# A hybrid decoder step on eight cores: the attention layer's twenty weight chunks go to TensorE whole, in fp32

## What was changed

The twenty chunks from the keys' first to the output's last are never split. TensorE reads each from its raw slot as the fp32 operand of one matmul, and the other operand (`hkv`, `hq`, `o1`) is one fp32 tile in place of two fp32r ones. Such a raw slot is free for the next transfer when TensorE has used the chunk (`used`). The remaining chunks are numbered anew for the split slots. The keys are read from one place in PSUM in place of two halves that are added. The keep-warm matmuls have half the columns, in fp32.

```diff
+WHOLE_CHUNKS = tuple(range(N_K1, N_FIN1))
+SPLIT_CHUNKS = [c for c in range(N_ALL) if c not in WHOLE_CHUNKS]
...
-        o_hi, o_lo = place("o_hi", [KT, N1], F32R), place("o_lo", [KT, N1], F32R)
-        hq = place("hq", [2, KT, N1], F32R)
-        hkv = place("hkv", [2, KT, NL], F32R, x2g_at)
+        o1 = place("o1", [KT, N1])
+        hq = place("hq", [KT, N1])
+        hkv = place("hkv", [KT, NL], F32, x2g_at)
...
+        def split_number(c):
+
+            return c - sum(w < c for w in WHOLE_CHUNKS)
+
         def split_of(c):
 
             if c < N_MORE:
                 return w_hi[:, c % SPLIT, :], w_lo[:, c % SPLIT, :]
-            slot = (c - N_MORE) % SPLIT2
+            slot = (split_number(c) - N_MORE) % SPLIT2
             return (hi2[:, slot, :], lo2[:, slot, :]) if slot < MORE_SPLIT else (w_hi[:, slot - MORE_SPLIT, :], w_lo[:, slot - MORE_SPLIT, :])
 
         def lo_ready(c):
 
             by_pool = sum(p <= c for p in POOL_CHUNKS)
-            return (pool_lo_done, by_pool) if c in POOL_CHUNKS else (lo_done, c + 1 - by_pool)
+            return (pool_lo_done, by_pool) if c in POOL_CHUNKS else (lo_done, split_number(c) + 1 - by_pool)
+
+        def raw_free(c):
+
+            return (used, c + 1) if c in WHOLE_CHUNKS else lo_ready(c)
 
         def slot_free(c):
 
             if c < N_MORE:
                 return max(c - SPLIT + 1, 0)
-            if c < N_MORE + SPLIT2:
-                return 0 if c < N_MORE + MORE_SPLIT else N_MORE
-            return c - SPLIT2 + 1
+            i = split_number(c)
+            if i < N_MORE + SPLIT2:
+                return 0 if i < N_MORE + MORE_SPLIT else N_MORE
+            return SPLIT_CHUNKS[i - SPLIT2] + 1
 
         def split_until(c):
 
             n, limit = c + 1, c + SPLIT + max(c - N_MORE + 2, 0) // 2
-            while n < min(N_ALL, limit) and slot_free(n) <= c:
+            while n < min(N_ALL, limit) and slot_free(n) <= c and not c <= n - RAW2 < N_FIN1:
                 n += 1
             return n
...
-                    sp.wait_ge(*lo_ready(i - RAW2))
+                    sp.wait_ge(*raw_free(i - RAW2))
...
+                if n in WHOLE_CHUNKS:
+                    return
...
-                copy(hkv[:, 0, m, :], x2[:, m, :], scale=g_col(G_KV, m)).then_inc(h_hi_done, 1)
+                copy(hkv[:, m, :], x2[:, m, :], scale=g_col(G_KV, m)).then_inc(h_done, 1)
                 square(1, m)
-                copy(hq[:, 0, m, :], x2[:, m, 0:N1], scale=g_col(G_ATT, m)).then_inc(h_hi_done, 1)
+                copy(hq[:, m, :], x2[:, m, 0:N1], scale=g_col(G_ATT, m)).then_inc(h_done, 1)
...
-                copy(k1[:, x, :], halves(x, NL)[:, 1, :]).then_inc(k1_b, 1)
...
-            split_before(N_O1 + 1)
             query_root(0)
-            split_before(N_O1 + 2)
             query_rows(1)
             query_root(1)
             S.activation(table_warm, eps, ACT.Exp)
             query_columns(0)
-            split_before(N_O1 + 4)
...
+                copy(o1[:, at, 0:OWN], ps[:, PV_BANKS[u], 0:256].rearrange("p (j q) -> p j q", j=GROUP))
+                copy(o1[:, at, OWN:N1], ps[:, PV_BANKS[u], PVS_AT:PVS_AT + 16].rearrange("p (j t) -> p j t", j=GROUP)).then_inc(oatt_done, 1)
...
-            split_before(N_O1 + 7)
+            split_before(N_FIN1 + 2)
...
+            def whole_ready(c):
+
+                pe.wait_ge(*raw_of(c)[1:])
...
-                    chunk_ready(N_K1 + x)
+                    whole_ready(N_K1 + x)
                 if x == 0:
-                    pe.wait_ge(h_lo_done, 2 * k + 1)
+                    pe.wait_ge(h_done, 2 * k + 1)
                 elif k == 0:
                     by_tokens(KT - 1).then_inc(x2t_mm, 1)
-                last = wide(halves(x, NL), tile(N_K1 + x, k), hkv[:, :, k, :], k == 0, k == KT - 1)
+                last = pe.matmul(ps[:, x, 0:NL], raw_of(N_K1 + x)[0][:, P * k:P * k + P], hkv[:, k, :], start=(k == 0), stop=(k == KT - 1))
...
+                some = hkv[:, :, :].rearrange("p k t -> p (k t)")
                 for _ in range(n):
-                    pe.matmul(halves(bank, NL), hkv[:, 0, 0, 0:P], hkv[:, :, 0, :], start=True, stop=True)
+                    pe.matmul(ps[:, bank, 0:NL // 2], some[:, 0:P], some[:, 0:NL // 2], start=True, stop=True)
...
-                        w = tuple(part[:, 512 * (k % 2):512 * (k % 2) + 512] for part in split_of(c))
-                        last = three(ps[0:N1, Q_BANKS[half], :], (hq[:, 0, k, :], hq[:, 1, k, :]), w, k == 0, k == KT - 1)
+                            pe.wait_ge(h_done, 2 * k + 2)
+                        w = raw_of(c)[0][:, 512 * (k % 2):512 * (k % 2) + 512]
+                        last = pe.matmul(ps[0:N1, Q_BANKS[half], :], hq[:, k, :], w, start=(k == 0), stop=(k == KT - 1))
...
-                w = tuple(part[:, i:i + 2 * P] for part in split_of(c))
+                    whole_ready(c)
+                w = raw_of(c)[0][:, i:i + 2 * P]
                 for bank, n, cols in ((2, N1, slice(0, N1)), (3, HALO, slice(N1, NL))):
-                    last = three(ps[0:n, bank, 0:2 * P], (hkv[:, 0, k, cols], hkv[:, 1, k, cols]), w, k == 0, k == KT - 1)
+                    last = pe.matmul(ps[0:n, bank, 0:2 * P], hkv[:, k, cols], w, start=(k == 0), stop=(k == KT - 1))
...
-                    pe.wait_ge(oatt_lo, k // GROUP + 1)
+                    pe.wait_ge(oatt_done, k // GROUP + 1)
                 if half == 0:
-                    chunk_ready(c)
+                    whole_ready(c)
...
-                last = by_token(WO_BANKS[half], (o_hi[:, k, :], o_lo[:, k, :]), c, 512 * half, k == 0, k == KT - 1)
+                last = pe.matmul(ps[0:N1, WO_BANKS[half], :], o1[:, k, :], raw_of(c)[0][:, 512 * half:512 * half + 512], start=(k == 0), stop=(k == KT - 1))
...
-                dve.wait_ge(h_hi_done, 2 * m + 1)
-                stt(hkv[:, 1, m, :], x2[:, m, :], g_col(G_KV, m), hkv[:, 0, m, :].bitcast(F32), ALU.mult, ALU.subtract).then_inc(h_lo_done, 1)
-                dve.wait_ge(h_hi_done, 2 * m + 2)
-                stt(hq[:, 1, m, :], x2[:, m, 0:N1], g_col(G_ATT, m), hq[:, 0, m, :].bitcast(F32), ALU.mult, ALU.subtract).then_inc(h_lo_done, 1)
...
-                last = tt(k1[:, x, :], k1[:, x, :], halves(x, NL)[:, 0, :], ALU.add)
...
-            tt(k1[:, :, :], k1[:, :, :], over(rstd2[:, :], 2), ALU.mult).then_inc(k1_raw, 2)
+            dve.wait_ge(used, N_K1 + 2)
+            tt(k1[:, :, :], ps[:, 0:2, 0:NL], over(rstd2[:, :], 2), ALU.mult).then_inc(k1_raw, 2)
...
-            for u in range(2):
-                dve.wait_ge(oatt_done, u + 1)
-                at = slice(u * GROUP, u * GROUP + GROUP)
-                tt(o_lo[:, at, 0:OWN], ps[:, PV_BANKS[u], 0:256].rearrange("p (j q) -> p j q", j=GROUP), o_hi[:, at, 0:OWN].bitcast(F32), ALU.subtract)
-                src = ps[:, PV_BANKS[u], PVS_AT:PVS_AT + 16].rearrange("p (j t) -> p j t", j=GROUP)
-                tt(o_lo[:, at, OWN:N1], src, o_hi[:, at, OWN:N1].bitcast(F32), ALU.subtract).then_inc(oatt_lo, 1)
-                if u == 0:
-                    split_before(N_O1 + 7)
...
```

More of the change, by code:

```diff
@@ L340, in build @@
         layer1_in, s1_sums = sem("layer1_in"), sem("s1_sums")
-        h_hi_done, h_lo_done, tok_rstd_done = sem("h_hi_done"), sem("h_lo_done"), sem("tok_rstd_done")
-        k1_b, k1_raw, v1_done, k1_sq, k1_sum, k1_sqrt, k1_done = (sem("k1_b"), sem("k1_raw"), sem("v1_done"), sem("k1_sq"), sem("k1_sum"),
+        h_done, tok_rstd_done = sem("h_done"), sem("tok_rstd_done")
+        k1_raw, v1_done, k1_sq, k1_sum, k1_sqrt, k1_done = (sem("k1_raw"), sem("v1_done"), sem("k1_sq"), sem("k1_sum"),
                                                                   sem("k1_sqrt"), sem("k1_done"))
@@ L348, in build @@
         s1_mm, s1_max, s1_exp, s1_prob, pt_mm, pt_done = sem("s1_mm"), sem("s1_max"), sem("s1_exp"), sem("s1_prob"), sem("pt_mm"), sem("pt_done")
-        pv_mm, oatt_done, oatt_lo, xa_done, xa_root = sem("pv_mm"), sem("oatt_done"), sem("oatt_lo"), sem("xa_done"), sem("xa_root")
+        pv_mm, oatt_done, xa_done, xa_root = sem("pv_mm"), sem("oatt_done"), sem("xa_done"), sem("xa_root")
         wo_mm, xa_rstd_done, h1_mm, h1_hi_done, h1_lo_done = sem("wo_mm"), sem("xa_rstd_done"), sem("h1_mm"), sem("h1_hi_done"), sem("h1_lo_done")
@@ L801, in _ @@
             ahead(N_K1)
-            for x in range(2):
-                act.wait_ge(used, N_K1 + x + 1)
-                copy(k1[:, x, :], halves(x, NL)[:, 1, :]).then_inc(k1_b, 1)
             act.wait_ge(stat_mm, 2)
@@ L870, in attended @@
                 at = slice(u * GROUP, u * GROUP + GROUP)
-                copy(o_hi[:, at, 0:OWN], ps[:, PV_BANKS[u], 0:256].rearrange("p (j q) -> p j q", j=GROUP))
-                copy(o_hi[:, at, OWN:N1], ps[:, PV_BANKS[u], PVS_AT:PVS_AT + 16].rearrange("p (j t) -> p j t", j=GROUP)).then_inc(oatt_done, 1)
+                copy(o1[:, at, 0:OWN], ps[:, PV_BANKS[u], 0:256].rearrange("p (j q) -> p j q", j=GROUP))
```

(14 more changed lines are left out.)

## The computation

```python
def _shared_kv(x, pos, ln_kv, w_kv, k_norm):
    kv = _rms(x, ln_kv) @ w_kv                       # 1024 x 512
    k, v = kv[..., :256], kv[..., 256:]              # 4 heads of 64 each
    return _rope(_rms(k, k_norm), pos), v

def _window_layer(x, pos, kk, vv, mask, ln, w_q, q_norm, sink, w_o, banded):
    q = (_rms(x, ln) @ w_q).reshape(B, L, 16, 64)    # 1024 x 1024
    q = _rope(_rms(q, q_norm), pos)
    o = _sink_attend(q, kk, vv, mask, sink)          # softmax over 128-token window and a sink
    return o.reshape(B, L, 1024) @ w_o               # 1024 x 1024

x = x + _window_layer(...)
x = x + (silu(a) * b) @ w_ffn_out[1]                 # a, b = halves of _rms(x) @ w_ffn_in[1], 2816 wide
```

## The kernel as it stood

| | |
|---|---|
| time of the profiled execution | 626.19 us |
| span of the slowest core, core 0 (cores 614.7 to 624.6 us) | 624.6 us |
| mean granted TensorE clock of core 0 | 0.974 |
| busy over the span: TensorE, VectorE, ScalarE | 94%, 74%, 57% |
| chain that ended last: PE, DMA, DVE, issue, ACT | 67%, 11%, 9%, 5%, 5% |
| 480 to 490 us: PE busy, clock, DMA share | 6.85 us, 1.00, 0.28 |
| 500 to 510 us: PE busy, clock, DMA share | 8.16 us, 0.99, 0.32 |
| 510 to 520 us: PE busy, clock, DMA share | 8.98 us, 1.00, 0.83 |
| 520 to 530 us: PE busy, clock, DMA share | 9.47 us, 1.00, 0.73 |
| 530 to 540 us: PE busy, clock, DMA share | 9.66 us, 1.00, 0.99 |
| 540 to 560 us: PE busy, clock, DMA share | 20.00 us, 1.00, 1.00 |
| 560 to 626 us: PE busy, clock, DMA share | 57.24 us, 0.95, 0.79 |

### Profiler output for the unedited kernel

One profiled execution on the slowest core, in us unless ns is written; L12 is line 12 of the kernel. 1 busy time (PEld: TensorE's weight loads), 2 busy tenths in 40 slices (PEclk: granted clock), 3 DMA queues, 4 the chain that ended last, 5 costly groups with the idle time before them and its releaser, 6 DMA issues.

```text
span 624.6 us, 11837 instructions; the slowest of 8 cores (614.7 to 624.6 us)
## 1 busy us (share of the span) xinstructions
PE 588.5 (94%) x3870; PEld 522.9 (84%) x3870; DVE 460.1 (74%) x679; ACT 359.1 (57%) x569; POOL 128.8 (21%) x141
## 2 busy tenths in 40 slices
PE   7779999999999999998899999999999889999896
PEld 6779998999999989997899999999996665566553
DVE  4578557677758776776889877767779667998784
ACT  5535134435544445555587766656565677987772
POOL 0063031402150222023434555421010100000000
PEclk9979999999999999997899999999999699999989
DMA  8975144553554162463899966737665357999992
GB/s 237 328 226 169 34 119 148 175 168 95 177 194 169 47 210 83 134 205 102 267 334 343 300 242 217 237 117 256 198 218 189 109 166 220 297 341 344 302 353 84
DMA packets 36739, 127.31 MB, mean 204 GB/s; under 512 B 4233, under 2 KB 6302, under 8 KB 36680
## 3 DMA queue, kind: packets, MB, share of 16 engines
q1 hardware_dynamic: 33056, 117.23, 57.9%
q0 software_dynamic: 2272, 8.23, 4.1%
q10 hardware_dynamic: 1352, 1.11, 0.7%
HBM read 123.77 MB, written 3.03 MB: 203 GB/s over the span
## 4 chain that ended last, share of the span: by engine, by line
PE 67%; DMA 11%; DVE 9%; issue 5%; ACT 5%; POOL 1%; SPq 0%; DVEq 0%; ACTq 0%; POOLq 0%
PE ps L958 23%; PE ps L959 12%; PE ps L951 6%; DMA raw<-in_w 6%; PE ps L953 6%; PE ps L952 6%; PE ps L960 3%; DMA row_raw<-in_xrow 2%; PE ps L992 2%; PE ps L993 2%; DVE w_lo L1411 2%; ACT w_hi L601 2%; DVE lo L1411 2%; DMA w_raw<-in_wr 2%; PE ps L1013 1%
## 5 line engine op out<-in xcount | busy, mean ns | idle before, releaser
L1411 DVE TENSOR_TENSOR w_lo<-w_raw,w_hi 128x1024 fp32r<-128x1024 f32 x82 | 104.5, 1278 | 24.3 <-ACT w_hi L601 23.9
L601 ACT ACTIVATE w_hi<-w_raw 128x1024 fp32r<-128x1024 f32 x83 | 87.0, 1054 | 32.1 <-PE ps L993 12.0
L1411 DVE TENSOR_TENSOR lo<-raw,hi 128x1024 fp32r<-128x1024 f32 x67 | 81.0, 1221 | 10.2 <-ACT hi L601 9.4
L601 ACT ACTIVATE hi<-raw 128x1024 fp32r<-128x1024 f32 x67 | 69.6, 1054 | 7.4 <-DMA raw<-in_w 4.6
L958 PE MATMUL ps<-x2g,hi 128*128 128x392 f32 x182 | 54.4, 361 | 0.0
L1411 DVE TENSOR_TENSOR w_lo<-raw,w_hi 128x1024 fp32r<-128x1024 f32 x38 | 45.8, 1221 | 7.3 <-ACT w_hi L601 7.0
L959 PE MATMUL ps<-x2g,lo 128*128 128x196 f32 x208 | 48.8, 255 | 0.0
L601 ACT ACTIVATE w_hi<-raw 128x1024 fp32r<-128x1024 f32 x38 | 39.4, 1052 | 6.8 <-DMA raw<-in_w 6.2
L958 PE MATMUL ps<-x2g,w_hi 128*128 128x392 f32 x126 | 39.0, 370 | 0.4 <-DVE x2g L1415 0.4
L959 PEld LDWEIGHTS ps<-x2g,lo 128*128 128x128 f32 x208 | 39.3, 190 | 0.0
L1411 DVE TENSOR_TENSOR lo<-w_raw,hi 128x1024 fp32r<-128x1024 f32 x28 | 33.7, 1223 | 7.4 <-ACT hi L601 7.0
(11 more groups left out here) (385 smaller groups left out, 1780.2 us busy)
## 6 DMA issues: line engine op xcount, KB each, us to landing
raw<-in_w SPq DMA_DIRECT2D x105, 512.0 KB, 7.4
w_raw<-in_wr SPq DMA_DIRECT2D x64, 512.0 KB, 3.8
w_raw<-in_w SPq DMA_DIRECT2D x47, 512.0 KB, 5.4
row_raw<-in_xrow SPq DMA_DIRECT2D x4, 512.0 KB, 11.3
s<-in_state POOLq DMA_DIRECT2D x4, 512.0 KB, 5.4
out_st_s<-s POOLq DMA_DIRECT2D x4, 512.0 KB, 5.0
dec<-in_dec POOLq DMA_DIRECT2D x4, 384.0 KB, 4.4
x_raw<-in_x SPq DMA_DIRECT2D x4, 320.0 KB, 7.8
```

The lines of the kernel that those rows point to most:

```text
L601: copy = lambda out, src, **kw: S.activation(out, src, ACT.Copy, **kw)
L1411: tt = lambda out, a, b, op: V.tensor_tensor(out, a, b, op)
```

## A guess before measuring

TensorE and the softmax's steps were taken to set the order around attention, with the weight stream behind. Start of the second SwiGLU within 2 us, stream 1.5 to 3 us behind, sum about +1 us: 626 us, 8 in 10 between 617 and 634.

## Timing with the edit

New time over old: 1.0103, so slower.

The changed kernel takes 631.32 us (median of 4 runs, 630.87 to 631.75) against 624.79 us, a ratio of 1.0103 with a 95% interval of 1.0088 to 1.0118: 6.5 us slower. The forecast was 626 us.

The account below looks back on a forecast made before the run.

Parts of the forecast that it names:

- The lowered clock would vanish: TensorE's half clock at 490 to 500 us, ahead of the output projection, may vanish, worth up to 3 us.
- the balance before the SwiGLU: TensorE's added work against the waits, splits and half clock removed: second SwiGLU starts within 2 us of before.
- TensorE's work grows by about 5 us: Attention layer: queries and output projection pay about 1.6 to 2.5 us each, values and keys 1 to 1.5 together.
- waits of 1.3 us for the value chunks' lower parts go: TensorE no longer waits for the two value chunks' lower parts, about 1.3 us off the path.
- Splits and waits leave the path between values and output: Before 489.19 us the gap shrinks from 3.7 to about 1.5 us; attended output's and first tile's lower parts save 0.5 each.
- The weight stream falls behind by one or two chunks: Held raw slots let two SwiGLU chunks, not about six, land before the output projection; the saturated part loses 1.5 to 3 us.
- Gains and losses ahead of the weight stream are hidden by it: In the second SwiGLU, the saturated weight stream hides gains and losses made before it; the sum is about +1 us.

## Afterwards

### Why the prediction was right in its range and wrong in its sum

The forecast was 626 us within 617 to 634; measured were 631.3. Direction and range held; the size did not, 1 us foreseen and 6.5 measured. The kernel is slower because TensorE's stages of the attention layer became 3.8 us longer and the second SwiGLU 2.0 us, and because the full clock between values and output, which was to pay for it, did not come on the cores that end the launch. That missing clock is the main cause of the miss: it was counted as up to 3 us of gain, and getting it was worth about 4.

- **The lowered clock would vanish (up to 3 us, counted in the balance before the SwiGLU): failed, and this is the main cause.** The changed kernel needs 16.9 us from the last value matmul to the output projection's first at full clock (1.00) and 20.0 to 21.3 us on the cores where the granted clock falls to 0.50 there. That happened on four of eight cores in one profiled execution and on six of eight in another, and the launch ends with its slowest core. With four keep-warm matmuls added in that stretch, and nothing else, all eight cores took 16.9 us and the ratio to the kernel before fell from 1.0103 (1.0110 on a second chip) to 1.0041 (on a third): about 4 of the 6.5 us. The kernel before loses the clock there too (19.1 to 21.5 us on seven of eight cores, 17.9 on the eighth); so the change did not add a fall of the clock, it failed to earn what would have paid for its costs.
- **TensorE's work grows by about 5 us, and waits of 1.3 us for the value chunks' lower parts go: the difference was right, 3.7 against 3.8 us, by luck.** Both terms were too small. A 512-column product takes 0.86 us in fp32 (6.87 us for eight), not about 0.8, against 0.69 us in three passes; TensorE's busy time rose by 3.1 us in queries and values, 2.6 in the output projection and 0.7 in the keys, 6.4 together. Its idle time fell by 1.5 us in queries and values and by 1.1 in the output projection, where the forecast counted none. Nor was it the dropped splits that ended these waits: with the fp32 matmuls and all splits kept, the two stages took the same 21.7 and 16.2 us. Net, queries and values went from 20.1 to 21.7 us, the output projection from 14.7 to 16.2, the keys from 5.4 to about 6.1. The Trainium skill, "FP8 and Floating Point Precision", section "TensorE Precision Notes", has true fp32 go through the array in four passes. The traces come near it: 0.86 us beside four times the 0.23 us of one fp32r pass, 0.92.
- **Splits and waits leave the path between values and output, some 2.7 us: too large.** On cores at full clock that stretch went from 17.9 to 16.9 us, 1.0 us. The wait for ScalarE did shrink as foreseen: the first keep-warm matmuls start 1.6 us after the values in place of 3.5. But the next thing that TensorE needs, the turned queries from VectorE, came 4.0 us after the values in place of 4.6, so most of it became another wait, of 0.86 us. With the fp32 matmuls and all splits kept, the stretch took 17.3 us; so leaving out the splits and the lower parts is worth 0.4 us there.
- **The weight stream falls behind by one or two chunks, 1.5 to 3 us: right, though the count was low.** At the second SwiGLU's first matmul 58.2 chunks were still to come in place of 54.5, so 3.7 behind; 10 us later it was 52.7 against 50.4, so 2.3. From there the SwiGLU took 98.9 us in place of 96.9. Holding the raw slots until use, in the kernel before with all its splits, gave just this (58.2 chunks, 99.2 us) and 1.0015 of the time (0.9999 to 1.0032). Making four of the chunks eight times smaller gave nothing (58.1 left, ratio 1.0110), since the stream waits there for slots that the output projection has yet to release. Three raw slots more and one pair of split slots fewer in the changed kernel took the SwiGLU to 94.2 us and the ratio to 0.9969; seven of eight cores kept the clock there, so not all of it is the slots' doing.
- **Gains and losses ahead of the weight stream are hidden by it: failed.** The full clock gained by the four keep-warm matmuls lies ahead of the SwiGLU, and it reached the end: the SwiGLU took 99.1 us with them and 98.9 without (100.0 on the second chip), and the time fell by about 4 us. The fp32 matmuls and the held slots, with all splits kept, cost 1.0032 of the time together, 2 us, at a clock that stayed full (17.3 us between values and output on all cores). The fp32 matmuls alone cost 1.0006, the held slots alone 1.0015.

The sum thus reads: 3.8 us in TensorE's stages and 2.0 in the SwiGLU make 5.8 us, near the measured 6.5, on cores that get nothing back between values and output. With the full clock 20.1 - 16.9 = 3.2 us come back, 2.2 by the clock (20.1 to 17.9) and 1.0 by the shorter path, which leaves 2.6 us; measured with the added keep-warm matmuls was 0.41% of 627 us, 2.6 us.

What stays open is why the clock falls. With the fp32 matmuls and all splits kept, the clock held in three profiled kernels (17.3 us on 24 of 24 cores), while with the three passes and all splits it fell on most cores. Either form of the keep-warm matmuls gave 1.0032 and 1.0035 with the splits, and 1.0110 and 1.0097 without, so their form alone is not it. What takes the clock, given the fp32 matmuls, is therefore in the rest of the change: the dropped splits and lower parts, the order of the later splits, or the keys in fp32. These were not taken apart, and the whole chunks with three fp32r passes in place of the fp32 matmul were not measured. How long TensorE is busy in the stretch does not by itself tell it either: it was 12.5 or 13.5 of 17.3 us in the kernels with the splits, which kept the clock on every core, 13.2 of 16.9 on the cores of the changed kernel that kept it while others fell, and 14.0 of 16.9 with the added matmuls, where all kept it. Whether four more keep-warm matmuls, or thirteen raw slots, would speed up the kernel before as well was not tried.

### What to carry to other kernels

Before a half clock is counted as a gain, look at every core's stretch, as the launch ends with the slowest: a change can reach full clock on two cores and leave six at half. Where a slot is freed by its reader and no longer by a copy, count which transfers wait for that reader; here the stream stood at 2 GB/s for 10 us and came back 3.7 chunks short. A forecast should price a refund only with a row at the level it hopes for, and put its absence into the sum of the slowest core. And when a wait goes, look for what the engine needs next: here 1.9 us of wait for one engine became 0.9 us of wait for another.

### What the runs showed of the hardware that was not expected

- Two cores of one execution did the same work ahead of the same place (1.55 us, then 1.14 us busy in two stretches of 2 us), and one fell to 0.50 of the clock and stayed there for about 14 us while the other kept 1.00. The Trainium skill, "TensorE: Matmul & The Clock Gate", Part 1, says that the gate follows how busy TensorE has been recently. The added matmuls, which kept all eight cores at 1.00, agree with it; the two cores show that equal work just before is not enough to tell which way it goes.
- In one profiled execution six of eight cores ran at a mean granted clock of 0.81 from about 509 or 510 us to the end, in every stretch looked at, as short as 2 us. The SwiGLU took 106 us there in place of 99.
- With the fp32 matmuls in place, the kernel with less work on VectorE and ScalarE (50 us less busy time in all than the kernel before) lost TensorE's clock on four and on six cores, and the variants that keep the splits kept it on all eight. TensorE was not busier in those variants: 12.5 us of 17.3 between values and output in two of them, against 13.2 of 16.9 on the changed kernel's cores at full clock.
